# Turning the finished output chunks of a differential attention one chunk earlier

## The edit

`turn_out(c)` on TensorE and `copy_out(c)` on ScalarE stand at round i = 4c + 12 in place of 4c + 16. The waits that protect bank 7 follow by one. The products with chunk 4 move from behind the loop into its last four rounds, and three chunks (5, 6, 7) rather than four are left behind it, two of them still to be turned there.

```diff
             def turn_q(c):
                 if c:
                     pe.wait_ge(l_kT_ready, Q0 + c)
-                if c >= 5:
-                    pe.wait_ge(d_outT, c - 4)
+                if c >= 4:
+                    pe.wait_ge(d_outT, c - 3)
...
             def turn_out(c):
                 pe.wait_ge(d_out_scaled, c + 1)
-                pe.wait_ge(l_kT_ready, Q0 + min(c + 5, KC))
+                pe.wait_ge(l_kT_ready, Q0 + min(c + 4, KC))
...
-                if i % TT == 0 and i >= 16:
-                    turn_out(i // TT - 4)
+                if i % TT == 0 and i >= 12:
+                    turn_out(i // TT - 3)
                 if 0 <= i - 3 < UNITS:
                     turn_diff(i - 3)
                 if i >= UNITS:
                     if i == UNITS:
                         pe.wait_ge(l_probs, U0 + UNITS)
                         out_begin(pe)
-                    out_products(pe, i - UNITS, range(4))
-            for c in range(4, KC):
-                if c > 4:
+                    out_products(pe, i - UNITS, range(5))
+            for c in range(5, KC):
+                if c > 5:
                     turn_out(c)
                 pe.wait_ge(d_outT, c + 1)
...
-                if i % TT == 0 and 16 <= i <= UNITS:
-                    copy_out(i // TT - 4)
-            for c in range(KC - 3, KC):
+                if i % TT == 0 and 12 <= i <= UNITS:
+                    copy_out(i // TT - 3)
+            for c in range(KC - 2, KC):
                 copy_out(c)
```

## The computation

```python
def one_block(qblk):
    sc = jnp.einsum('bhcqd,bhckd->bhcqk', qblk, k, preferred_element_type=f32) * scale
    p = jax.nn.softmax(sc, axis=-1)
    a = p[:, :, 0] - lam * p[:, :, 1]
    return jnp.einsum('bhqk,bhkd->bhqd', a.astype(v.dtype), v, preferred_element_type=f32)

o = lax.map(one_block, qb)
o = o.transpose(1, 2, 0, 3, 4).reshape(b, B_HEADS, s_len, 2 * HEAD_DIM)
o = rms_norm_2(o, sub_g) * (1.0 - lam_init)
return merge_heads(o).astype(u.dtype) @ w_out
```

## Baseline

| | |
|---|---|
| median of 3 runs | 3272.16 us (3266.07 to 3277.65) |
| the profiled execution | time 3266.07 us, span 3264.3 us |
| PE, DVE, ACT, POOL busy over the span | 93%, 23%, 18%, 10% |
| busy within 2464 to 2580 us (most of the changed loop): PE, DVE, ACT, POOL | 88.52, 89.88, 72.99, 58.64 of 116 us |
| busy within 2580 to 2618 us (its end and tail): PE, DVE, ACT, POOL | 35.09, 7.87, 9.16, 14.42 of 38 us |
| granted TensorE clock in these two stretches | 0.99 and 1.00 |
| starts of the second and third `turn_out` | 2536.13 and 2551.48 us: one chunk in 15.35 us |

### One profiled run, no edit

The page is one execution under the profiler, slowest core; times in us unless marked ns, Lnnn a source line. Parts: engine busy times, 40 slices in busy tenths (PEclk is TensorE's granted clock), DMA queues, the critical chain, the costliest instruction groups (busy, mean ns, idle before and its releaser), DMA issues.

```text
span 3264.3 us, 27021 instructions
## 1 busy us (share of the span) xinstructions
PE 3020.3 (93%) x10596; PEld 1537.2 (47%) x10596; DVE 743.5 (23%) x1730; ACT 603.1 (18%) x1288; POOL 333.8 (10%) x578
## 2 busy tenths in 40 slices
PE   7999878899998877999999999999998899999999
PEld 3465522344655223445664644444444464644444
DVE  3533311135333111114522100000116522100001
ACT  3332200123322000103512200000105422100000
POOL 2101111021011110001300000000003500000000
PEclk9999999899999899999999999999999999999999
DMA  3113599921135999421011222122220030222121
GB/s 139 45 46 148 217 420 414 369 98 45 46 148 201 419 418 359 150 77 52 27 54 50 78 77 77 64 77 77 77 77 27 1 103 26 77 77 77 65 103 52
DMA packets 111802, 421.02 MB, mean 129 GB/s; under 512 B 9009, under 2 KB 13105, under 8 KB 83889
## 3 DMA queue, kind: packets, MB, share of 16 engines
q1 hardware_dynamic: 98304, 381.94, 30.7%
q0 software_dynamic: 12784, 35.13, 2.8%
q10 hardware_dynamic: 576, 2.10, 0.2%
HBM read 408.64 MB, written 27.26 MB: 134 GB/s over the span
## 4 chain that ended last, share of the span: by engine, by line
PE 59%; issue 24%; DMA 10%; DVE 2%; POOLq 2%; POOL 2%; ACT 1%; DVEq 0%; SPq 0%; ACTq 0%
PE ps L402 15%; PE ps L2255 10%; PE ps L2526 9%; DMA ring_feat<-in_w 9%; PE ps L2594 5%; PE ps L1054 3%; PE ps L1563 3%; PE ps L2353 2%; PE ps L1603 2%; PE ps L2373 2%; DMA tmp<-normed,route_i 1%; PE ps L1810 1%; PE ps L1821 1%; PE ps L1833 1%; PE ps L691 1%
## 5 line engine op out<-in xcount | busy, mean ns | idle before, releaser
L2526 PE MATMUL ps<-ring_feat 128*128 128x512 f32 (+1 forms) x1536 | 605.2, 557 | 0.0
L2526 PEld LDWEIGHTS ps<-ring_feat 128*128 128x128 f32 x1536 | 291.5, 190 | 311.7 <-issue 305.2
L2255 PE MATMUL ps<-ring_feat 128*128 128x512 f32 x768 | 330.3, 592 | 0.0
L402 PE MATMUL ps<-ring_feat 128*96 128x512 f32 (+3 forms) x768 | 306.8, 556 | 4.4 <-DVE tmp L457 4.4
L2594 PE MATMUL ps<-ring_feat,tmp 128*128 128x512 f32 x704 | 302.8, 592 | 0.0
L2255 PEld LDWEIGHTS ps<-ring_feat 128*128 128x128 f32 x768 | 145.6, 190 | 181.8 <-issue 181.8
L402 PEld LDWEIGHTS ps<-ring_feat 128*128 128x128 f32 (+1 forms) x768 | 139.8, 184 | 156.5 <-issue 119.5
L2594 PEld LDWEIGHTS ps<-ring_feat,tmp 128*128 128x128 f32 x704 | 133.6, 190 | 167.4 <-issue 167.4
L2353 PE MATMUL ps<-ring_feat 128*128 128x512 f32 x448 | 194.6, 593 | 2.9 <-ACT ring_feat L2499 2.2
L1563 PE MATMUL ps<-ring_feat,tmp 128*64 128x512 f32 x512 | 134.0, 675 | 52.8 <-DMA ring_feat<-in_w 48.4
L1563 PE MATMUL ps<-big,tmp 128*64 128x512 f32 x512 | 120.9, 618 | 44.6 <-DMA big<-in_w 35.9
(11 more groups left out here) (370 smaller groups left out, 3208.8 us busy)
## 6 DMA issues: line engine op xcount, KB each, us to landing
big<-in_w SPq DMA_DIRECT2D x48, 2048.0 KB, 17.6
ring_feat<-in_w SPq DMA_DIRECT2D x48, 2048.0 KB, 17.7
ring_feat<-in_w_gate_up SPq DMA_DIRECT2D x22, 2048.0 KB, 8.0
ring_feat<-in_w_mix_in SPq DMA_DIRECT2D x12, 2048.0 KB, 8.1
ring_feat<-in_w_down SPq DMA_DIRECT2D x10, 2048.0 KB, 7.2
big<-in_w_mem_kv SPq DMA_DIRECT2D x6, 2048.0 KB, 20.6
ring_feat<-in_w_out SPq DMA_DIRECT2D x4, 2048.0 KB, 8.6
tmp<-expert_out SPq DMA_DIRECT2D x16, 512.0 KB, 4.6
```

Of the source, the lines that this page charges most:

```text
L402: yield T.matmul(bank, lhs(k), rhs(k), start=k == 0, stop=k == n - 1)
L2255: yield T.matmul(bank, featv[:, k, t * P:(t + 1) * P], w[:, k, :], start=k == 0, stop=k == KC - 1)
L2526: m = T.matmul(bank[:, tokens], w[:, kk, o:o + P], featv[:, kk, tokens], start=kk == 0, stop=kk == KC - 1)
```

## Timing with the edit

New time over old: 1.0091, so slower.

The changed kernel took 3298.99 us (median of 4 runs, 3298.32 to 3309.48), the kernel before 3271.86 us (4 runs): ratio 1.0091, 95% interval 1.0063 to 1.0117. The change made the kernel slower, by 27 us in the medians.

The account below looks back on a forecast made before the run. The prediction took no single engine as the loop's bound, but the in-order queues passing units between engines. It summed 15 (loop stalls) + 2 (end) - 0.8 (copy wait) to about +16 us: 3288 us, between 3275 and 3299.

Parts of the forecast that it names:

- The direction: Whole kernel: slower, chance 0.75; within 0.3% had 0.2, faster by over 0.3% had 0.05.
- the wait: Differential attention loop: TensorE waits 4.1 us for GpSimd's scaling in each of five rounds, 3 us remaining in each: +15 us.
- the end: Loop's end: a sixth transpose waits 4.3 us for the scaling, counted as +2 us because ScalarE's copies might catch up.
- The quarter: Loop: the estimated part of each 4.1 us stall absorbed by TensorE's present idle waits, 3.7 us in a round.
- The gain: Tail behind the loop: one wait for a copy goes, 0.78 us saved.
- The rival named in the prediction: Loop: TensorE's present waits take nearly all of each stall, only the tail's 0.78 us is felt, 3271.4 us; no separate chance given.

## Afterwards

### Why the prediction was wrong in size

The prediction was 3288 us, at most 3299, as a loss of about 16 us; the kernel became slower by a ratio of 1.0091, 27 us in the medians, and the changed stage grew by 29.6 us in the traces. The direction and the wait were right; a term, the half clock behind each wait, was missing, and another, the end, was too small.

**Main cause.** TensorE works through its loop in order, and the change puts the transpose of a finished chunk ahead of the end of GpSimd's scaling of that chunk. TensorE waits 4.0 to 4.3 us for it, six times, 24.6 us in all, and the next unit's scores stand behind. At full clock these waits make the stage 18.9 us longer; the half clock at which TensorE runs behind them adds the other 10.7. With the same transposes three units later, where the scaling has ended 7.7 us earlier (2544.98 against 2552.73 us in one round), and with the rest of the change kept, the chunk that leaves the end included, the kernel took 0.9993 of the time before (0.9983 to 1.0003).

**The wait: right.** The prediction took the stall as 4.1 us, of which a quarter would be absorbed, 3 us in each of five rounds, +15. With TensorE kept busy during the wait, so that its clock stayed at 1.00, a round took 18.48 us on average (five in 92.42 us) in place of 15.30 (five in 76.49 us): 3.2 us each, +15.9. The absorbed part is waiting that stood there before: VectorE's result had kept TensorE for 6.9 us in all, after the change for 0.3, with the clock held up and without. The quarter was an estimate that no row gave, so that it came this close is in part luck.

**The clock: the missing term.** The prediction priced the instructions behind a wait by their old durations. But TensorE's granted clock stood at 0.50 behind the waits, 1.2 in place of 2.4 GHz: four transposes took 1.11 us, not 0.60, and in the loop about six us passed before it stood at 1.00 again. These instructions lead to the scores for which VectorE, ScalarE and GpSimd wait (VectorE's maximum had waited 6.82 us for them), so the loss passes into the round. Filling each wait with 32 transposes that compute nothing needed removed it: the round fell from 20.44 to 18.64 us, the stage by 10.7 us, the kernel from 3298.99 to 3288.96 us. The Trainium skill, "TensorE: Matmul & The Clock Gate", section "HAM oscillation", describes a loop whose matmul engine pays for a clock drop in every iteration, since each has a wait for a DMA. Here the wait is for GpSimd, and the trace agrees: the transposes behind each of the six waits took 1.11 or 1.12 us, and the clock stood at 0.50 over 5.6 to 6.0 us behind each of the first five and over 3.6 us behind the sixth.

**The end: too small.** The end is the stretch from the loop's last scaling to the last product of the projection's first half. The prediction took the sixth wait as 4.3 us (its rows give 2585.95 - 2581.58 = 4.4) and counted 2 of them, since ScalarE's copies might catch up, less 0.78 us for the copy wait that goes: +1.2. Nothing was caught up, as the stretch behind the last wait is nearly all TensorE's own work (38.0 us busy of 40.65): at full clock the end was 3.0 us longer (40.65 in place of 37.64 us), with the half clock 4.7. The gain was too small in the sum as well: without waits the end was 1.5 us shorter than before, not 0.8.

**Summed in the traces:** 15.9 (waits in the loop) + 3.0 (end) + 10.7 (clock) = 29.6 us. The rival named in the prediction, that present waits would take nearly all of each stall, fell: with the clock held up, 3.2 of the 4.1 us stayed in each round. A single wait in the loop alone, with the half clock behind it, made its round 5.0 us longer, and the rounds behind took 15.34 and 14.75 us, against 15.38 and 14.78 without it.

### What to carry to other kernels

Before an instruction is moved forward in an in-order queue, compare when its input is ready with when the engine gets there: here 2540.2 against 2536.1 us in the trace of the kernel before, and these rows alone gave the wait. Where the engine is TensorE, price the work behind a wait of that length at both clocks and not by the rows of the undisturbed loop: here the half clock added 10.7 us to the 18.9 us that the waits cost at full clock. Three units later the same move had no cost that shows, and it gained no more than 1.3 us in the stage, below what the runs resolve.

### What the hardware showed that I had not expected

Work that computes nothing needed made the kernel 10 us faster (3288.96 against 3298.99 us), because it kept TensorE's clock up through a wait. And the clock does not follow the wait in front of it alone: with a single chunk turned early, so that one long wait stood in the loop, TensorE stood at 0.58 from 2586 us on, more than 40 us after that wait and behind waits of 1.68 and 1.96 us, while with no chunk turned early it kept 1.00 at the same place of the loop behind waits of 1.70 and 1.97 us. Likewise the last group of products of the memory attention, behind the same waits of 1.31 and 0.66 to 0.67 us in all five traces, took 3.70 us in two of them and 5.40 us in three. What decides is not shown by these runs.
